# Attention in pairs of heads with interleaved products, and constant products ahead of a wait on TensorE

### What does this kernel compute?

```python
# A: per head two score maps of 32 channels, blocks of 128 queries
sc = jnp.einsum("bqhcd,bkhcd->bhcqk", qblk, k) * scale
sc = jnp.where(kpos[None, :] <= qpos[:, None], sc, -jnp.inf)
p = jax.nn.softmax(sc, axis=-1)
pd = p[:, :, 0] - lam * p[:, :, 1]
out = jnp.einsum("bhqk,bkhd->bqhd", pd, v)
# C: per head one score map of 64 channels, three dilated windows merged by their denominators
# then: a = rms_norm(a) * gate, c = c * gate, y = concat([a, b, c]) @ w_out, x + rms_norm(y)
```

### Which lines change?

1. The order of units goes by pairs of heads: for each block of queries both heads of a pair, then the next block.
2. The two score maps of a unit of A, and the maps of both heads of a pair of C, are computed with their products alternating; the two maps read different rows of the tiles (32 rows each for A, 64 for C).
3. The product with V is made for both heads of a pair at once, alternating, into partitions 0 to 63 and 64 to 127 of one PSUM bank; its result is copied once for a pair. There are four buffers PT in place of two.
4. Score maps of at most 512 columns take one bank, so that four of them can stand at once.
5. Ahead of the wait for the probabilities TensorE makes zero to four constant products (identity times ones, 128 columns), into the bank that the transposes then overwrite, 100 in all; and 16 more at the start of the stage, into another bank. Nothing reads them.

```diff
-UNITS = [(h, q) for h in range(HA + HC) for q in range(NQ)]
+UNITS = [(2 * p + r, q) for p in range((HA + HC) // 2) for q in range(NQ) for r in range(2)]
...
-        ITEMS += [("s", _u + 1, c) for c in range(2 if UNITS[_u + 1][0] < HA else 1)]
+        if UNITS[_u + 1][0] < HA:
+            ITEMS += [("s", _u + 1, c) for c in range(2)]
+        elif _u % 2:
+            ITEMS += [("s", _u + 1, 0), ("s", _u + 2, 0)]
...
+def banks_of(it):
+
+    i = ITEM_NO[it]
+    wide = it[0] == "norm" or (it[0] == "s" and UNITS[it[1]][1] >= 4)
+    return [2 * (i % 2), 2 * (i % 2) + 1] if wide else [2 * (i % 2) + i // 2 % 2]
...
+BUSY_A, BUSY_C = (4, 4, 4, 3, 2, 1, 0, 0), (2, 2, 2, 1, 0, 0, 0, 0)
...
-        PT = [at(f"PT{i}", [P, NQ, P]) for i in range(2)]
+        PT = [at(f"PT{i}", [P, NQ, P]) for i in range(4)]
...
-            def core_evac(u):
-                h, q = UNITS[u]
-                r = 64 * (h % 2)
-                act.wait_ge(attended, u + 1)
-                d = tile_of[("qa0", "qa1", "qc0", "qc1")[h // 2]]
-                act.wait_ge(split_done, 4 * (h // 2 + 1))
-                act.activation(d[r:r + 64, q * P:(q + 1) * P], ps[r:r + 64, RB, 128:256],
-                               ACT.Copy).then_inc(core_out, 1)
+            def core_evac(n):
+                p, q = divmod(n, NQ)
+                act.wait_ge(attended, n + 1)
+                d = tile_of[("qa0", "qa1", "qc0", "qc1")[p]]
+                act.wait_ge(split_done, 4 * (p + 1))
+                act.activation(d[:, q * P:(q + 1) * P], ps[:, RB, 128:256], ACT.Copy).then_inc(core_out, 1)
...
-                for c in range(2 if h < HA else 1):
-                    it = ("s", u, c)
+                if h < HA:
+                    its = [(("s", u, c), DKA * (2 * (h % 2) + c), DKA) for c in range(2)]
+                else:
+                    its = [(("s", u + c, 0), DHC * c, DHC) for c in range(2)]
+                for it, _, _ in its:
                     keep_free(pe, it)
-                    out = score_bank(it)
-                    r0 = DKA * (2 * (h % 2) + c) if h < HA else DHC * (h % 2)
-                    r = slice(r0, r0 + (DKA if h < HA else DHC))
-                    for k0 in range(0, w, 512):
-                        ck_ = slice(k0, min(w, k0 + 512))
-                        pe.matmul(out[:, ck_], qh[r, cq], kh[r, ck_], start=True, stop=False)
-                        pe.matmul(out[:, ck_], qh[r, cq], kl[r, ck_], start=False, stop=False)
-                        ins = pe.matmul(out[:, ck_], ql[r, cq], kh[r, ck_], start=False, stop=True)
-                    ins.then_inc(scored, 1)
+                for k0 in range(0, w, 512):
+                    ck_ = slice(k0, min(w, k0 + 512))
+                    for x, y, first, last in ((qh, kh, True, False), (qh, kl, False, False), (ql, kh, False, True)):
+                        for it, r0, n in its:
+                            ins = pe.matmul(score_bank(it)[:, ck_], x[r0:r0 + n, cq], y[r0:r0 + n, ck_],
+                                            start=first, stop=last)
+                            if last and k0 + 512 >= w:
+                                ins.then_inc(scored, 1)
+
+            def keep_busy(n, bank):
+
+                for _ in range(n):
+                    pe.matmul(ps[:, bank, 0:P], ident[:], ones[:], start=True, stop=True)
...
-                pe.wait_ge(pd_done, u + 1)
...
+                    if g == 0:
+
+                        keep_busy((BUSY_A if h < HA else BUSY_C)[q], 4 + i % 2)
+                        pe.wait_ge(pd_done, u + 1)
...
-                v = v_a if h < HA else v_c
-                f = (h % 4) * 64
+                v = v_a if 2 * p < HA else v_c
                 for k in range(q + 1):
-                    ins = pe.matmul(ps[r:r + 64, RB, 128:256], v[:, k, f:f + 64],
-                                    PT[u % 2][:, k, :], start=(k == 0), stop=(k == q))
+                    for r in range(2):
+                        f = ((2 * p + r) % 4) * 64
+                        ins = pe.matmul(ps[64 * r:64 * r + 64, RB, 128:256], v[:, k, f:f + 64],
+                                        PT[(2 * n + r) % 4][:, k, :], start=(k == 0), stop=(k == q))
                 ins.then_inc(attended, 1)
 
             for u in range(-1, NU + 2):
-                if u + 1 < NU:
+                if u + 1 < NU and (UNITS[u + 1][0] < HA or u % 2):
                     scores(u + 1)
-                if u >= 2:
-                    attend(u - 2)
+                if u >= 3 and u % 2:
+                    attend((u - 3) // 2)
+                if u <= 0:
+                    keep_busy(8, JB)
                 if 1 <= u <= NU:
                     turn(u - 1)
```

More of the change, by code:

```diff
@@ L114 @@
 NQ = S // P
-UNITS = [(h, q) for h in range(HA + HC) for q in range(NQ)]
+UNITS = [(2 * p + r, q) for p in range((HA + HC) // 2) for q in range(NQ) for r in range(2)]
 NU = len(UNITS)
+NPQ = NU // 2
 LRU_AT = {1 + 11 * f: f for f in range(4)}
 NORM_AT = {47: 0, 55: 1}
+V_C_AT = 20
 MIX_C_AT = 52
@@ L136 @@
 ITEM_NO = {it: i for i, it in enumerate(ITEMS)}
+def banks_of(it):
+    i = ITEM_NO[it]
+    wide = it[0] == "norm" or (it[0] == "s" and UNITS[it[1]][1] >= 4)
+    return [2 * (i % 2), 2 * (i % 2) + 1] if wide else [2 * (i % 2) + i // 2 % 2]
+BEFORE = {it: sorted({max(j for j in range(ITEM_NO[it]) if b in banks_of(ITEMS[j])) for b in banks_of(it)
+                      if any(b in banks_of(x) for x in ITEMS[:ITEM_NO[it]])}) for it in ITEMS}
 NS_BEFORE = [sum(x[0] == "s" for x in ITEMS[:i + 1]) for i in range(len(ITEMS))]
@@ L448, in keep_free @@
         def keep_free(eng, it):
-            i = ITEM_NO[it]
-            if i >= 2:
-                b = ITEMS[i - 2]
+            for i in BEFORE[it]:
+                b = ITEMS[i]
                 if b[0] == "s":
@@ L458, in score_bank @@
         def score_bank(it):
-            return flat[:, (ITEM_NO[it] % 2) * S:(ITEM_NO[it] % 2 + 1) * S]
+            b = banks_of(it)
+            return flat[:, b[0] * 512:(b[-1] + 1) * 512]
         ALL_CHUNKS = 3 * NT
@@ L647, in _ @@
             for u in range(NU + 1):
-                h, q = UNITS[u] if u < NU else (8, 0)
-                if u == UNITS.index((HA, 2)):
-                    sp.wait_ge(scored, ITEM_NO["s", UNITS.index((HA, 1)), 0] + 1)
+                if u == V_C_AT:
                     sp.wait_ge(split_done, 8)
@@ L794, in _ @@
             for u in range(NU):
-                h, q = UNITS[u]
-                if 4 <= q and h in (0, 2, 4):
-                    split_pair(h // 2 + 1, q - 4)
+                if u < 48 and 4 <= u % 16 < 8:
+                    split_pair(u // 16 + 1, u % 4)
                 sample_events(PSTEPS + 2 * u)
@@ L819, in _ @@
                     t = tile_of[f"qa{p}"]
-                    pool.wait_ge(core_out, 2 * NQ * (p + 1))
+                    pool.wait_ge(core_out, NQ * (p + 1))
                     pool.wait_ge(lru_mix, 4)
@@ L831, in _ @@
                     t = tile_of["qc0"]
-                    pool.wait_ge(core_out, 6 * NQ)
+                    pool.wait_ge(core_out, 3 * NQ)
                     pool.wait_ge(c_gate_in[0], 16)
@@ L1026, in pt_evac @@
                     act.wait_ge(turned, i + 1)
-                    if u >= 2:
-                        act.wait_ge(attended, u - 1)
-                    act.activation(PT[u % 2][:, 4 * g:4 * g + nb, :],
+                    if u >= 4:
+                        act.wait_ge(attended, (u - 4) // 2 + 1)
+                    act.activation(PT[u % 4][:, 4 * g:4 * g + nb, :],
                                    ps[:, 4 + i % 2, 0:nb * P].rearrange("p (k n) -> p k n", n=P), ACT.Copy)\
                        .then_inc(pt_out, 1)
-            def core_evac(u):
-                h, q = UNITS[u]
-                r = 64 * (h % 2)
-                act.wait_ge(attended, u + 1)
-                d = tile_of[("qa0", "qa1", "qc0", "qc1")[h // 2]]
-                act.wait_ge(split_done, 4 * (h // 2 + 1))
-                act.activation(d[r:r + 64, q * P:(q + 1) * P], ps[r:r + 64, RB, 128:256],
-                               ACT.Copy).then_inc(core_out, 1)
+            def core_evac(n):
[4 more added lines that the diff above has]
+                act.activation(d[:, q * P:(q + 1) * P], ps[:, RB, 128:256], ACT.Copy).then_inc(core_out, 1)
             def other_items(u):
@@ L1110, in split_wo @@
                     act.wait_ge(picked_c, NB)
-                    act.wait_ge(attended, HA * NQ)
+                    act.wait_ge(attended, HA // 2 * NQ)
                 if k >= 6:
@@ L1122, in _ @@
                     root_steps(u)
-                if u >= 2:
-                    core_evac(u - 2)
+                if u >= 3 and u % 2:
+                    core_evac((u - 3) // 2)
                 if 1 <= u <= NU:
@@ L1145, in _ @@
                     sample_events(PSTEPS + 2 * u + 1)
-            act.wait_ge(attended, NU)
+            act.wait_ge(attended, NPQ)
             a_tail(act)
@@ L1592, in _ @@
                 if k == 0:
```

(50 more changed lines are left out.)

### Where does the old version spend its time?

How to read it: one execution, slowest core, us unless ns; L and a number is a source line. 1 busy time by engine, 2 the same in 40 slices (tenths; PEclk the granted TensorE clock), 3 DMA queues, 4 the chain that set the end, 5 groups by cost and what they waited for, 6 DMA issues and landing times.

```text
span 798.1 us, 11837 instructions
## 1 busy us (share of the span) xinstructions
PE 727.9 (91%) x4406; PEld 583.6 (73%) x4406; DVE 524.9 (66%) x845; ACT 334.6 (42%) x731; POOL 294.1 (37%) x195
## 2 busy tenths in 40 slices
PE   3699999999979999999899998897698899899996
PEld 2599998888858888888656675665466666678884
DVE  5765576555357869777688867979957594772122
ACT  7623232321412222342148746679277666651101
POOL 2343555557546546558223215402406620000000
PEclk9899999999989999999959669799687799999999
DMA  7843877968679689876832522000302603422331
GB/s 220 276 128 110 236 210 224 295 219 290 184 242 359 224 290 309 293 257 210 275 109 68 91 67 81 28 1 20 113 1 80 157 3 81 1 75 87 106 106 54
DMA packets 80244, 123.32 MB, mean 155 GB/s; under 512 B 13751, under 2 KB 57063, under 8 KB 80186
## 3 DMA queue, kind: packets, MB, share of 16 engines
q0 software_dynamic: 18432, 67.12, 25.5%
q1 hardware_dynamic: 61754, 55.43, 24.1%
HBM read 109.79 MB, written 12.77 MB: 154 GB/s over the span
## 4 chain that ended last, share of the span: by engine, by line
PE 73%; DVE 11%; DMA 6%; ACT 5%; issue 4%; POOL 1%; SPq 0%; ACTq 0%; DVEq 0%
PE ps L1796 11%; PE ps L1797 10%; PE ps L1798 10%; PE ps L1857 8%; PE ps L1841 4%; PE ps L1771 4%; PE ps L1921 4%; PE ps L1922 4%; PE ps L1923 4%; PE ps L1824 3%; PE ps L1826 3%; PE ps L1825 2%; DMA qrep_c<-q_d 2%; PE ps L1874 2%; DVE T L1440 2%
## 5 line engine op out<-in xcount | busy, mean ns | idle before, releaser
L1796 PE MATMUL ps<-xh,wh 128*128 128x344 f32 x576 | 195.2, 339 | 1.5 <-DVE xl L1189 1.5
L1797 PE MATMUL ps<-xl,wh 128*128 128x344 f32 x576 | 185.3, 322 | 0.0
L1798 PE MATMUL ps<-xh,wl 128*128 128x344 f32 x576 | 185.1, 321 | 0.0
L1796 PEld LDWEIGHTS ps<-xh,wh 128*128 128x128 f32 x576 | 109.4, 190 | 22.5 <-issue 21.8
L1797 PEld LDWEIGHTS ps<-xl,wh 128*128 128x128 f32 x576 | 109.7, 190 | 0.0
L1798 PEld LDWEIGHTS ps<-xh,wl 128*128 128x128 f32 x576 | 109.4, 190 | 0.0
L732 POOL DMA_INDIRECT kbuf<-in_cache_a_k,index x64 | 80.6, 1259 | 76.9 <-DVE sc L1248 60.3
L740 POOL DMA_INDIRECT vbuf<-in_cache_a_v,index x64 | 66.5, 1038 | 97.8 <-PE ps L1771 84.9
L1246 DVE TENSOR_TENSOR prod<-kbuf,qrep 128x1024 f32<-128x1024 f32 x64 | 80.6, 1260 | 25.7 <-DMA kbuf<-in_cache_a_k,index 22.8
L725 POOL TENSOR_TENSOR wl<-wraw,wh 128x1024 fp32r<-128x1024 f32 x24 | 64.0, 2665 | 85.6 <-ACT wh L850 85.6
L1018 ACT ACTIVATE E<-T,negmax 128x128 f32<-128x128 f32 (+7 forms) x96 | 73.6, 769 | 22.6 <-DVE negmax L1440 22.4
(11 more groups left out here) (261 smaller groups left out, 1241.3 us busy)
## 6 DMA issues: line engine op xcount, KB each, us to landing
wraw<-in_w_in SPq DMA_DIRECT2D x24, 512.0 KB, 7.5
gate_d<-passing SPq DMA_DIRECT2D x8, 516.0 KB, 4.4
TMP<-gate_d SPq DMA_DIRECT2D x8, 516.0 KB, 4.2
xraw<-in_x_prompt SPq DMA_DIRECT2D x8, 512.0 KB, 4.1
out<-nat SPq DMA_DIRECT2D x8, 512.0 KB, 6.0
kc<-in_w_out SPq DMA_DIRECT2D x8, 512.0 KB, 3.5
x_res<-in_x_prompt SPq DMA_DIRECT2D x8, 512.0 KB, 4.1
out<-y_sb SPq DMA_DIRECT2D x8, 512.0 KB, 2.8
```

The source lines that it names most:

```text
L1796: pe.matmul(pr, wh[t % 2][:, k, :], xh[:, k, cols], start=(k == 0), stop=False)
L1797: pe.matmul(pr, wh[t % 2][:, k, :], xl[:, k, cols], start=False, stop=False)
L1798: ins = pe.matmul(pr, wl[t % 2][:, k, :], xh[:, k, cols], start=False, stop=(k == KT - 1))
```

### What were the times without the change?

| | |
|---|---|
| time, median of 3 | 799.36 us (798.73 to 800.34) |
| the profiled execution's own time | 799.9 us |
| its span in the trace | 798.1 us |
| PE (TensorE) busy | 727.9 us, 91% |
| DVE (VectorE) busy | 524.9 us, 66% |
| ACT (ScalarE) busy | 334.6 us, 42% |
| POOL (GpSimd) busy | 294.1 us, 37% |
| mean granted TensorE clock | 0.927 |

### What was predicted before the run?

TensorE was taken to set the pace for most of attention (400 to 680 us), VectorE for the rest. Of 56 us freed, less 10 for constant products and 13 for waits, 33 us were gained: 766 us, range 742 to 790.

### What happened to the run time?

Change in run time: -0.91%.

| | before | after |
|---|---|---|
| median of 20 runs | 799.62 us (796.06 to 803.97) | 793.67 us (787.5 to 803.57) |
| ratio to before, 95% interval | | 0.9909 (0.9886 to 0.9931) |
| span of the profiled execution | 798.1 us | 791.5 us |

The change makes the kernel 0.9% faster, some 6 us by the medians; 33 us were forecast, and 793.67 us lies above the range of 742 to 790.

What follows compares the result with a forecast made beforehand.

Steps and rivals of the forecast that it cites:

- Products with V and scores take 113 us of the chain of waits and will halve, 56 us freed: Attention, 400 to 680 us: products with V (18.6%) and score lines (21.8%), 113 us, become about 57 when interleaved.
- 13 of the freed 56 us end in waits on VectorE and ScalarE: Attention stage: 13 us of the 56 us freed on TensorE were deducted as ending in waits on VectorE and ScalarE.
- VectorE was idle for only 59 of 256 us: Attention without 420 to 444 us: VectorE has 59 us idle, so the chain can't take all 56 us freed.
- 10 us for the constant products: Attention: 100 constant products at 0.25 us are 25 us, much of it while TensorE waits anyway; 10 us charged.
- Slower, if the emptier TensorE is granted less clock, about 840 us: Most of attention at clock 0.50, as from 454 to 464 us: remaining products double, about 840 us; chance of slower 0.08.
- From 545 to 575 us VectorE is busy throughout and nothing can be won: Attention, 545 to 575 us: VectorE is busy 29.3 of 30 us, so the change can win nothing there.

### Why was the prediction wrong?

The kernel became 0.9% faster (ratio 0.9909, 0.9886 to 0.9931), about 6 us, where 33 us were forecast. The direction was right, the size wrong. The main cause: most of the TensorE time that came free became idle time, because the other engines, through which each unit also passes, were close behind. In the changed kernel without its constant products TensorE was busy for 208 us of the attention stage in place of 267, 59 us less; its idle time rose from 30 to 80 us, and the stage got 9 us shorter (297 to 288 us). Runs that built the change up in steps show where (time as a ratio to the kernel before; TensorE's idle time in the stage, 30 us before, from one trace each):

| what the kernel has | ratio, 95% interval | step | TensorE idle |
|---|---|---|---|
| order of units by pairs of heads, more banks and buffers | 1.0028 (0.9983 to 1.0073) | +0.3% | 36 us |
| and both heads in one turn, products in series | 1.0147 (1.0081 to 1.0214) | +1.2% | 65 us |
| and products alternating | 0.9928 (0.9912 to 0.9945) | -2.2% | 80 us |
| and constant products: the change | 0.9909 (0.9886 to 0.9931) | -0.2% | 67 us |

So the alternation gave about 17 us, but from a start that the regrouping for it had made some 12 us slower than the kernel before. More than half of the rise in TensorE's idle time had come with the regrouping, before any products alternated.

- **"Products with V and scores take 113 us of the chain of waits and will halve, 56 us freed."** Right as to the products. Seven key blocks of two heads with V take 1.75 us after the change, of one head 1.74 us before it. The page "TensorEngine Tiling (Array Packing)" of the Trainium skill says under "Key Properties" that different tiles of the array load weights and multiply in parallel; the trace agrees. That TensorE's busy time fell by 59 us, so close to 56, is partly luck: with both heads in one turn and the products still in series it had already fallen from 267 to 248 us, for a reason that was not tried, and the alternation itself took away 40.
- **"13 of the freed 56 us end in waits on VectorE and ScalarE."** This is the term that failed: it was 50 us and not 13, the rise of TensorE's idle time without the constant products. The chain of waits names who came last; it doesn't say how close behind the next one was. The prediction had seen that VectorE was idle for only 59 of 256 us, and that it waits at every unit, and still let most of the gain through. How close the two stand, two cuts show. Two of three score products left out of the changed kernel gave 0.6%; 33 us of VectorE's work left out gave 0.2%; both together 2.4%, nearly three times the sum of the two. So neither engine sets the pace by itself: where one gives way, the other holds the unit up. Even with both cuts each of the two stood idle for some 70 of the stage's 272 us, and of some 56 us of work taken away 19 came off the time; a unit still passes from TensorE to VectorE to ScalarE to VectorE to TensorE and ScalarE, each in program order.
- **Nothing was charged for handling two heads in one turn.** The prediction priced the products and the constants, not the regrouping, and with the products in series that cost 1.2%, some 10 us (1.0147 against 1.0028, whose intervals just don't meet). ScalarE copies the result of the products with V ahead of its next exponentials. With both heads' products in one piece it waited up to 6.1 us at a time for the result and 64 us in all, where it had been 48, and VectorE's waits for exponentials in front of the reciprocal rose from 8.8 to 25.8 us. That these waits make up the 1.2% is argued from the traces, not shown. With the products alternating ScalarE waited for 38 us and VectorE for 15, so how much of the price is left in the changed kernel stays open. That step holds two more things: both maps of C in one turn, and the wait for both score banks before a unit of A begins. How the 1.2% divide among the three was not tried.
- **"10 us for the constant products."** They are neither cost nor gain within the error: 0.9928 without, 0.9909 with them. Two opposite effects are seen in the traces: behind the 16 at the start VectorE stands for 6.8 us, without them for 0.7, and the mean granted clock of the attention stage (of the two levels 1.2 and 2.4 GHz) is 0.84 of full speed with them and 0.77 without. The page "TensorE: Matmul & The Clock Gate" of the Trainium skill says in its Part 1 that activity of the array releases a clock that is throttled by default; the trace agrees. What each of the two effects is worth by itself no run shows.
- **"Slower, if the emptier TensorE is granted less clock, about 840 us."** It didn't come about: the forecast needed a clock of 0.50 in most of the stage, and even without constant products the mean there was 0.77, with the kernel still 0.7% faster than before.
- **"From 545 to 575 us VectorE is busy throughout and nothing can be won."** Right: it was busy 29.3 of 30 us there before and 28.8 after, and from the first of C's masks to the fourth it took 19.7 us before and 20.0 after.

What stays open: how much the alternation gives without the lumping. With the alternation of A's score maps alone the kernel before went to 0.9962 (0.9924 to 1.0001), which is too near to 1 to say. There, too, what came free stood idle: in its trace TensorE was busy 15 us less in the stage, and idle for 51 us in place of 30.

### What carries over to other kernels?

When several engines work in a ring on small units, an engine's share of the chain of waits is not what the kernel gains when that engine gets faster: here 59 us came free on TensorE, and the kernel gained 6. Look at the idle time of the next busiest engine and at what it waits for, and try the cut on both engines at once: here 0.6% and 0.2% alone, 2.4% together. And price the regrouping that a faster product needs, in a run of its own: here it cost 1.2% before the faster products paid for it. A longer piece of work that an engine waits for delays all that stands behind it in that engine's order.

### What did the runs show of the hardware?

- A VectorE operation can take much longer beside a GpSimd operation. In the changed kernel the same scaling took 0.41 us for 256 columns and, three microseconds later, 1.69 us for 384 columns, beside a GpSimd subtraction of 2.38 us, 0.23 us after whose end it ended:

```profile
412.06 0.41 DVE L1466 TENSOR_SCALAR E<-E,rden,neglam 128x256 f32<-128x256 f32 x1
...
414.17 2.38 POOL L801 TENSOR_TENSOR QL<-qa,QH 128x1024 fp32r<-128x1024 f32 x1
...
415.09 1.69 DVE L1466 TENSOR_SCALAR E<-E,rden,neglam 128x384 f32<-128x384 f32 x1
```

  With all of these operations cut to 128 columns this scaling still took 22.8 us in all (712 ns on the mean) and the second one (L1470) 20.5, where 11 and 9 had been reckoned. That is where the cut fell short and took away 33 us of VectorE time, not 55:

```profile
L1466 DVE TENSOR_SCALAR E<-E,rden,neglam 128x128 f32<-128x128 f32 x32 | 22.8, 712 | 1.2
L1470 DVE TENSOR_SCALAR E<-E,rden 128x128 f32<-128x128 f32 x32 | 20.5, 642 | 1.1
```

  The page "SBUF — State Buffer" of the Trainium skill says under "SBUF: two separate sides" that a GpSimd operation and a VectorE operation of certain kinds (in a two-port mode, or with two inputs in SBUF) take turns with a shared pair of ports, which the one that starts first holds for its whole instruction. The rows agree with it; no run here isolates it.
- In the profile after, ScalarE stood still once for 6.1 us, released by something that the trace doesn't name. Its cause was not tried.

```profile
680.72 0.28 ACT L1054 ACTIVATE qc<-ps 128x128 f32<-128x128 f32 x1 [6.13 <-remote]
```
